# Six norms of one block chain: mean squares kept as four columns with tokens on partitions, and spread back by identity products

## The chip, the cores and the metric

The kernel is one program on one core of a Trainium2 chip. The metric is device time of that core in microseconds (us), the median of several executions; lower is better. One further execution was taken by the hardware profiler, and all rows below come from it.

## What is computed

Two transformer-like blocks run one after the other on a sequence of 512 tokens with 1024 features. All numbers are float32. Around the large products (a recurrent mixer, a dense feed-forward layer, a pooling mixer, a layer of 8 experts, attention, a feed-forward layer with a convolution) stand norms over the features. The two kinds that matter here are:

```
def layer_norm(x, g, b):
    xf = x.astype(jnp.float32)
    mean = jnp.mean(xf, axis=-1, keepdims=True)
    var = jnp.mean(jnp.square(xf - mean), axis=-1, keepdims=True)
    return ((xf - mean) * lax.rsqrt(var + LN_EPS) * g + b).astype(x.dtype)
...
hn = modulate(rms_norm(h, norm1_g[layer]), shift1, scale1)
```

`rms_norm` leaves out the mean and divides by the root of the mean square; `modulate` multiplies by one plus a scale and adds a shift, each one number per feature. Every token thus needs one number, the inverse root of its mean square, by which all its 1024 features are multiplied.

## The kernel before, in words

Activations lie transposed: a tile `[128, 8, 512]` has features on the partitions (8 tiles of 128) and the 512 tokens along the free axis. A sum over features is therefore a sum over partitions, and TensorE does it.

Six norms of this form stand in the program, each run once, each between two large stages that cannot overlap it. Four of them subtract a mean: `ln00` ahead of the dense feed-forward layer, `ln01` ahead of the pooling mixer, the norm ahead of the experts (here `ln10`; its tile is called `sb_moe_squares`), and `ln11` after the experts. Two are root-mean-square norms: `rms1` ahead of attention (`sb_qkv_squares`) and `rms2` ahead of the last layer (`sb_conv_squares`). `ln10` and `ln11` are written in class `Norm`, the other four in class `Entry`.

The steps of one norm are these. VectorE subtracts the mean from each of the 8 tiles (L357, L450). ScalarE squares each tile as it comes (L326, L433). TensorE multiplies the constant matrix `mean` (128 x 128, every entry 1/1024), held as the weights, with each tile of squares as the 512 moving columns, and adds the 8 results in PSUM bank 7 (L314, L425); every partition of the bank then holds the same 512 mean squares. A float32 product shows as two weight loads and two matmul records. In the two root-mean-square norms ScalarE squares five tiles and VectorE adds up the other three, so TensorE has 6 tiles instead of 8 (L314 and L317). ScalarE takes the root over 128 x 512 (L329, L436), VectorE the reciprocal over 128 x 512 (L373, L453), and VectorE multiplies each of the 8 tiles with it (L392, L456, L2031).

Below, "the sums" are the products of L314, L317 and L425, and "the multiplications" those of L392, L456 and L2031.

Two other things lie between these steps. First, `weights()` on ScalarE and VectorE splits the first weights of the next stage in a leading part and a rest (L218 and L225, `sb_hi_...` and `sb_lo_...`; L2321 and L2376 for the experts); in VectorE's program it stands ahead of the reciprocal. Second, `keep_warm` (L559) has TensorE multiply constants with 512 columns, into a bank that nobody reads, while it would otherwise wait. These are called filling products below.

After the multiplications of an `Entry` norm VectorE and ScalarE write for each tile a leading part and a rest, and TensorE starts on the next stage tile by tile (L239 to L241, L2678 to L2680). After `ln10` come the router's products (L2234), whose operands arrive tile by tile from VectorE.

Of the kernel before, what the change touches and what calls it, by code (L numbers as in the profile page):

```python
# [17 lines left out]
ALU = mybir.AluOpType  # L18
# [256 lines left out]
class Entry:  # L275
# [5 lines left out]
    def __init__(self, kernel, ctx, name, src, own, gamma, beta, layer, scale, shift, SQ, R, H, HH=None, HL=None):  # L281
        self.k, self.nc, self.src, self.own, self.SQ, self.R, self.H, self.HH, self.HL = kernel, kernel.nc, src, own, SQ, R, H, HH, HL
        self.gamma, self.beta, self.center = gamma, beta, beta is not None
        self.by, self.plus = (kernel.mod[:, layer, at:at + KT, 0] for at in (scale, shift))
        self.cols = kernel.sb(ctx, name + "_cols", 2, KT)
        self.squares = range(KT if self.center else 5)
        center = self.center
        self.pe_m = kernel.marks(name + "_pe", ["mean"] * center + ["var"])
# [13 lines left out]
    def tensor(self, pe, idle=None):  # L302
        ps, src, SQ, mean = self.k.ps, self.src, self.SQ, self.k.con("mean")
        if self.center:
            for x, part in enumerate((src[:, 6, :], src[:, 7, :], SQ[:, 2, :], SQ[:, 0, :])):
                if x == 2:
                    pe.wait_ge(self.pool_m.sem, self.pool_m.at("s45"))
                if x == 3:
                    pe.wait_ge(self.dve_m.sem, self.dve_m.at("s03"))
                last = pe.matmul(ps[:, 6, :], mean, part, start=(x == 0), stop=(x == 3))  # L310
            last.then_inc(*self.pe_m.did("mean"))
        for k in self.squares:
            pe.wait_ge(self.act_m.sem, self.act_m.at(f"q{k}"))
            last = pe.matmul(ps[:, 7, :], mean, SQ[:, k, :], start=(k == 0), stop=(k == KT - 1))  # L314
        if not self.center:
            pe.wait_ge(self.dve_m.sem, self.dve_m.at("s57"))
            last = pe.matmul(ps[:, 7, :], mean, SQ[:, 7, :], start=False, stop=True)  # L317
        last.then_inc(*self.pe_m.did("var"))
        self.k.keep_warm(pe, *(idle or (5, 7 if self.center else 9)))

    def scalar_sums(self, act, weights):
        S, dve_m, act_m = self.nc.scalar, self.dve_m, self.act_m
        for k in self.squares:
            if self.center:
# [3 lines left out]
        act.wait_ge(self.pe_m.sem, self.pe_m.at("var"))  # L328
        S.activation(self.R[:, :], self.k.ps[:, 7, :], ACT.Sqrt,  # L329
                     bias=self.k.tiny[:, 0:1] if self.center else self.k.tiny[:, 2:3]).then_inc(*act_m.did("root"))  # L330
# [17 lines left out]
    def vector_sums(self, dve, weights):  # L348
# [20 lines left out]
        else:  # L369
            V.tensor_copy(self.cols[:, 1, :], self.plus).then_inc(*dve_m.did("plus"))  # L370
        weights()
        dve.wait_ge(act_m.sem, act_m.at("root"))
        V.reciprocal(R[:, :], R[:, :]).then_inc(*dve_m.did("rec"))  # L373
        dve.wait_ge(dve_m.sem, dve_m.at("rec"))

    def vector(self, dve, weights):
        V, R, src, own, dve_m, act_m = self.nc.vector, self.R, self.src, self.own, self.dve_m, self.act_m
        self.vector_sums(dve, weights)
# [11 lines left out]
        for k in range(KT + 2):  # L390
            if k < KT:
                V.tensor_tensor(own[:, k, :], src[:, k, :], R[:, :], ALU.mult).then_inc(*dve_m.did(f"n{k}"))  # L392
            if k >= 2:
                whole(k - 2)


class Norm:


    def __init__(self, kernel, src, gamma, beta, layer, scale, shift, SQ, R):  # L400
# [3 lines left out]
        self.pe_m, self.act_m, self.dve_m, self.pool_m = (Marks(sem, names, at) for sem, names, at in zip(kernel.norm_sems, (  # L404
            ["mean", "var"], [f"q{k}" for k in tiles] + ["root"] + [f"x{k}" for k in tiles],
            ["s01", "s23", "s03"] + [f"c{k}" for k in tiles] + ["rec"] + [f"n{k}" for k in tiles] + [f"h{k}" for k in tiles],
# [7 lines left out]
    def tensor(self, pe, idle):  # L414
# [8 lines left out]
        for k in range(KT):  # L423
            pe.wait_ge(self.act_m.sem, self.act_m.at(f"q{k}"))
            last = pe.matmul(ps[:, 7, :], mean, SQ[:, k, :], start=(k == 0), stop=(k == KT - 1))  # L425
        last.then_inc(*self.pe_m.did("var"))
        self.k.keep_warm(pe, 5, idle)

    def scalar(self, act, weights):
# [5 lines left out]
        act.wait_ge(self.pe_m.sem, self.pe_m.at("var"))  # L435
        S.activation(self.R[:, :], self.k.ps[:, 7, :], ACT.Sqrt, bias=self.k.tiny[:, 0:1]).then_inc(*act_m.did("root"))  # L436
        for k in range(KT):
# [4 lines left out]
    def vector(self, dve, weights):  # L442
# [9 lines left out]
        dve.wait_ge(act_m.sem, act_m.at("root"))  # L452
        V.reciprocal(R[:, :], R[:, :]).then_inc(*dve_m.did("rec"))  # L453
        dve.wait_ge(dve_m.sem, dve_m.at("rec"))
        for k in range(KT):
            V.tensor_tensor(src[:, k, :], src[:, k, :], R[:, :], ALU.mult).then_inc(*dve_m.did(f"n{k}"))  # L456
        mod = self.k.mod
# [51 lines left out]
class Kernel:  # L509
# [46 lines left out]
    def keep_warm(self, pe, bank, products):  # L556

        for _ in range(products):
            pe.matmul(self.ps[:, bank, :], self.con("ones"), self.cst[:, 0:BANK], start=True, stop=True)  # L559

    def build(self):
# [1207 lines left out]
    def norm(self, name, src, gamma, beta, layer, scale, shift):  # L1769

        with ExitStack() as st:
            SQ, R = self.sb(st, name + "sq", KT, SEQ), self.sb(st, name + "r", SEQ)
            whole = Norm(self, src, gamma, beta, layer, scale, shift, SQ, R)
            with self.nc.Block() as block:
# [4 lines left out]
                @block.tensor  # L1779
                def _(pe):  # L1780
                    whole.tensor(pe, 14)

# [179 lines left out]
    def pool(self):  # L1962
# [11 lines left out]
        with ExitStack() as st:  # L1974
# [10 lines left out]
            with nc.Block() as block:  # L1985
# [25 lines left out]
                def _(pe):  # L2011
                    enter.tensor(pe, (0, 18))
                    pe.wait_ge(s_w, 16)
# [11 lines left out]
                def _(dve):  # L2025
# [4 lines left out]
                    for k in order:  # L2030
                        V.tensor_tensor(X[:, k, :], X[:, k, :], enter.R[:, :], ALU.mult).then_inc(*dve_m.did(f"n{k}"))  # L2031
                    dve.wait_ge(s_zero, 2)
# [50 lines left out]
    def experts(self):  # L2083
# [37 lines left out]
        with ExitStack() as st:  # L2121
# [39 lines left out]
            with nc.Block() as block:  # L2161
# [47 lines left out]
                def _(pe):  # L2209
# [19 lines left out]
                    pe.wait_ge(s_rc, 80)  # L2229
                    pe.matmul(ps[:, 6, 0:P], self.con("ones"), before[:, :], start=True, stop=True).then_inc(s_number, 1)  # L2230
                    self.keep_warm(pe, 5, 3)
# [141 lines left out]
                def _(dve):  # L2373
# [24 lines left out]
                    dve.wait_ge(s_number, 1)  # L2398
                    V.tensor_copy(number, ps[:, 6, 0:P]).then_inc(*did("number"))
                    dve.wait_ge(s_l, 1)  # L2400
# [933 lines left out]
```

## Time and profile before

| | us |
|---|---|
| median of 3 executions | 3071.47 |
| lowest and highest | 3071.23 and 3075.93 |
| the profiled execution, span from first to last instruction | 3074.5 |

The profiled execution has no time of its own beside its span; the span is 3.0 us (0.1%) above the median. The page of the profile gives each engine's busy time and share of the span. The other views list the instructions in order of time, by line of the kernel with first and last start, or by stretches of the span with the granted TensorE clock (1.00 is 2.4 GHz, 0.50 is 1.2 GHz; a value between them says for what part of the stretch each level was granted). PE is TensorE's matmul, PEld its weight load, DVE VectorE, ACT ScalarE.

### The profile page before, as it was taken

The page shows a single profiled execution, that of the slowest core. Times are in us where ns is not written, and L with a number is a line of the kernel's source. Part 1 is how long each engine was busy: PE and PEld are TensorE (multiplying, and loading weights), DVE is VectorE, ACT ScalarE, POOL GpSimd, SP SyncE. Part 2 cuts the span into 40 slices and gives each one's busy share as a digit, 9 for nine tenths or more (in the row PEclk, how much of TensorE's full clock was granted, in tenths as well). Part 3 has the DMA queues.
Part 4 walks back from the last instruction along what each step waited for, and adds up shares of the span by engine and source line. Part 5 has one row for each costly group of instructions (what it writes and reads, how often), then busy time and mean ns, then how long its engine had stood idle before and what let it go on. Part 6 is the DMA issues. An engine that isn't in the chain of part 4 may idle for free. (4 is left out here: it accounts for less than half of the span.)

```text
span 3074.5 us, 62779 instructions
## 1 busy us (share of the span) xinstructions
PE 2849.5 (93%) x26731; PEld 2327.5 (76%) x26731; DVE 1897.6 (62%) x3016; ACT 1430.8 (47%) x2197; POOL 526.5 (17%) x482
## 2 busy tenths in 40 slices
PE   7899899999989899999889999999979977999999
PEld 2795677777778568887559999999956744678877
DVE  4842565555565348755778888888864256466652
ACT  1213555565554242221347777777744346343331
POOL 1004345555551110000010000000010045100000
PEclk9999999999999999999999999999999989999999
DMA  5454000000000276655249999999923210222222
GB/s 207 175 197 137 27 21 21 21 21 21 4 3 4 101 266 265 271 193 186 86 175 423 361 370 366 372 368 367 370 89 105 87 36 19 97 70 96 96 96 82
DMA packets 73843, 482.11 MB, mean 157 GB/s; under 512 B 11107, under 2 KB 13027, under 8 KB 32144
## 3 DMA queue, kind: packets, MB, share of 16 engines
q1 hardware_dynamic: 59360, 418.48, 36.1%
q0 software_dynamic: 11952, 51.91, 4.6%
q10 hardware_dynamic: 2304, 8.39, 0.7%
q8 instruction: 180, 2.95, 0.4%
q14 instruction: 47, 0.39, 0.0%
HBM read 457.20 MB, written 34.13 MB: 160 GB/s over the span
## 5 line engine op out<-in xcount | busy, mean ns | idle before, releaser
L2376 DVE TENSOR_TENSOR sb_moe_w_lo<-w_ring,sb_moe_w_hi 128x1408 fp32r<-128x1408 f32 (+1 forms) x132 | 255.2, 1934 | 70.2 <-ACT sb_moe_w_hi L2321 68.1
L2224 PE MATMUL ps<-sb_moe_w_hi,sb_x_feat_lo 128*128 128x352 f32 x832 | 273.3, 329 | 5.7 <-DVE sb_moe_w_lo L2376 5.1
L2226 PE MATMUL ps<-sb_moe_w_hi,sb_x_feat_hi 128*128 128x352 f32 x832 | 267.6, 322 | 0.0
L2225 PE MATMUL ps<-sb_moe_w_lo,sb_x_feat_hi 128*128 128x352 f32 x832 | 266.9, 321 | 0.0
L2321 ACT ACTIVATE sb_moe_w_hi<-w_ring 128x2816 fp32r<-128x2816 f32 x80 | 204.3, 2554 | 3.0 <-DMA w_ring<-w_moe_up 2.2
L2224 PE MATMUL ps<-sb_moe_w_hi,sb_hid_feat_lo 128*128 128x256 f32 x572 | 163.2, 285 | 3.9 <-DVE sb_hid_feat_lo L2507 3.9
L2224 PEld LDWEIGHTS ps<-sb_moe_w_hi,sb_x_feat_lo 128*128 128x128 f32 x832 | 156.1, 188 | 12.3 <-issue 11.7
L2226 PE MATMUL ps<-sb_moe_w_hi,sb_hid_feat_hi 128*128 128x256 f32 x572 | 161.8, 283 | 0.0
L2225 PE MATMUL ps<-sb_moe_w_lo,sb_hid_feat_hi 128*128 128x256 f32 x572 | 161.8, 283 | 0.0
L2225 PEld LDWEIGHTS ps<-sb_moe_w_lo,sb_x_feat_hi 128*128 128x128 f32 x832 | 156.9, 189 | 0.0
L2226 PEld LDWEIGHTS ps<-sb_moe_w_hi,sb_x_feat_hi 128*128 128x128 f32 x832 | 156.1, 188 | 0.0
L1405 PE MATMUL ps<-sb_tb,w_ring 64*64 64x64 f32 x3840 | 140.3, 219 | 16.9 <-ACT sb_tb L1570 15.6
L1661 DVE STREAM_TRANSPOSE sb_tb<-sb_tb 128x128 f32<-128x128 f32 x384 | 103.2, 294 | 81.1 <-ACT sb_tb L1570 80.7
L1405 PEld LDWEIGHTS ps<-sb_tb,w_ring 64*64 64x64 f32 x3840 | 125.2, 135 | 31.1 <-ACT sb_tb L1570 23.8
L239 PE MATMUL ps<-sb_ffn_features,sb_hi_ffn 128*128 128x512 f32 x352 | 140.8, 400 | 5.7 <-DVE sb_ffn_features L388 3.1
L1570 ACT ACTIVATE sb_tb<-ps 128x128 f32<-128x128 f32 x480 | 116.2, 277 | 62.9 <-PE ps L1417 61.0
L239 PE MATMUL ps<-sb_conv_hl,sb_hi_conv 128*128 128x512 f32 x352 | 140.4, 399 | 4.2 <-DVE sb_conv_hl L388 4.1
L241 PE MATMUL ps<-sb_conv_hh,sb_hi_conv 128*128 128x512 f32 x352 | 140.4, 399 | 0.0
L240 PE MATMUL ps<-sb_conv_hh,sb_lo_conv 128*128 128x512 f32 x352 | 138.6, 394 | 0.0
L241 PE MATMUL ps<-sb_ffn_features,sb_hi_ffn 128*128 128x512 f32 x352 | 138.5, 393 | 0.0
L240 PE MATMUL ps<-sb_ffn_features,sb_lo_ffn 128*128 128x512 f32 x352 | 138.1, 392 | 0.0
L1664 DVE TENSOR_TENSOR sb_xs<-ps,sb_mask_level 128x128 f32<-128x128 f32 x480 | 112.4, 270 | 41.3 <-PE ps L1405 40.9
(540 smaller groups left out, 7729.6 us busy)
## 6 DMA issues: line engine op xcount, KB each, us to landing
w_ring<-w_moe_up SPq DMA_DIRECT2D x67, 1408.0 KB, 8.5
sb_hm<-w_ada SPq DMA_DIRECT2D x48, 1024.0 KB, 7.1
w_ring<-w_ffn SPq DMA_DIRECT2D x22, 1024.0 KB, 4.8
w_ring<-w_up SPq DMA_DIRECT2D x22, 1024.0 KB, 4.8
sb_b_again<-w_moe_up SPq DMA_DIRECT2D x13, 1408.0 KB, 8.7
sb_hm<-w_moe_up SPq DMA_DIRECT2D x13, 1408.0 KB, 8.3
sb_t_again<-w_moe_up SPq DMA_DIRECT2D x13, 1408.0 KB, 7.7
w_ring<-w_moe_down SPq DMA_DIRECT2D x13, 1408.0 KB, 7.7
```

The lines of the kernel that those rows point to most:

```text
L239: pe.matmul(out, w_hi[:, at:at + P], lo(k), start=(k == 0), stop=False)
L240: pe.matmul(out, w_lo[:, at:at + P], hi(k), start=False, stop=False)
L241: last = pe.matmul(out, w_hi[:, at:at + P], hi(k), start=False, stop=(k == KT - 1))
L1405: last = pe.matmul(ps[hh, i, d * CH:(d + 1) * CH], M[hh, d, 0, :], tb[hh, d, 0, :], start=True, stop=True)
L1570: S.activation(TB[:, s, i, :, int(lev == LAST), :], ps[:, i, 256:384].rearrange("p (d n) -> p d n", d=2), ACT.Copy).then_inc(*act_f.did("t ...
L1661: V.transpose(TB[:, s, i, :, 1, :], TB[:, s, i, :, 0, :]).then_inc(*dve_f.did(x))
L1664: V.tensor_tensor(Xs[:, i], ps[:, i, 0:P].rearrange("p (d n) -> p d n", d=2), mL[:, lev + 1, :, :], ALU.mult).then_inc(*dve_f.did("x" + x[ ...
L2224: pe.matmul(out, x_lo, w_hi, start=first, stop=False)
L2225: pe.matmul(out, x_hi, w_lo, start=False, stop=False)
L2226: return pe.matmul(out, x_hi, w_hi, start=False, stop=end)
L2321: S.activation(WH[:, s, :], raw[r], ACT.Copy).then_inc(rounded[s], 1)
L2376: return V.tensor_tensor(WL[:, s, w], raw[raw_at(c, i)[0]][:, w], WH[:, s, w].bitcast(F32), ALU.subtract)
```

## The change

The squares and the constant change places in the sums. Each tile of squares is cut in four pieces of 128 tokens; each piece is loaded as weights, and two columns of the constant `mean` move. The result has tokens on the partitions: bank 7 holds 128 x 4 mean squares (each twice). The root and the reciprocal then work on 128 x 4. To get the numbers back along the free axis, TensorE loads each of the four columns, repeated 128 times, as weights and moves the identity matrix; the result, 128 x 512 with equal rows, goes into bank 6, and VectorE multiplies with bank 6 where it multiplied with an SBUF tile. Between the sums and this spreading stand two filling products and a wait for the reciprocal; the remaining filling products follow it. In the two root-mean-square norms `weights()` on VectorE moves behind the reciprocal.

```diff
         for k in self.squares:
             pe.wait_ge(self.act_m.sem, self.act_m.at(f"q{k}"))
-            last = pe.matmul(ps[:, 7, :], mean, SQ[:, k, :], start=(k == 0), stop=(k == KT - 1))
+            last = self.k.token_sums(pe, SQ[:, k, :], k == 0, k == KT - 1)
...
         last.then_inc(*self.pe_m.did("var"))
-        self.k.keep_warm(pe, *(idle or (5, 7 if self.center else 9)))
+        bank, products = idle or (5, 5)
+        self.k.keep_warm(pe, bank, 2)
+        pe.wait_ge(self.dve_m.sem, self.dve_m.at("rec"))
+        self.k.token_spread(pe, self.R).then_inc(*self.pe_m.did("wide"))
+        self.k.keep_warm(pe, bank, products)
...
-        S.activation(self.R[:, :], self.k.ps[:, 7, :], ACT.Sqrt,
+        S.activation(self.R[:, 0:TT], self.k.token_means(), ACT.Sqrt,
...
-        weights()
+        if self.center:
+            weights()
         dve.wait_ge(act_m.sem, act_m.at("root"))
-        V.reciprocal(R[:, :], R[:, :]).then_inc(*dve_m.did("rec"))
-        dve.wait_ge(dve_m.sem, dve_m.at("rec"))
+        V.reciprocal(R[:, 0:TT], R[:, 0:TT]).then_inc(*dve_m.did("rec"))
+        if not self.center:
+            weights()
+        dve.wait_ge(self.pe_m.sem, self.pe_m.at("wide"))
...
-                V.tensor_tensor(own[:, k, :], src[:, k, :], R[:, :], ALU.mult).then_inc(*dve_m.did(f"n{k}"))
+                V.tensor_tensor(own[:, k, :], src[:, k, :], self.k.ps[:, 6, :], ALU.mult).then_inc(*dve_m.did(f"n{k}"))
...
+    def token_sums(self, pe, squares, first, end):
+
+        for t in range(TT):
+            last = pe.matmul(self.ps[:, 7, 2 * t:2 * t + 2], squares[:, t * P:(t + 1) * P], self.con("mean", 0, 2),
+                             start=first and t == 0, stop=end and t == TT - 1)
+        return last
+
+    def token_means(self):
+
+        return self.ps[:, 7, 0:2 * TT].rearrange("p (t n) -> p t n", n=2)[:, :, 0]
+
+    def token_spread(self, pe, column):
+
+        for t in range(TT):
+            last = pe.matmul(self.ps[:, 6, t * P:(t + 1) * P], column[:, t:t + 1].broadcast_to([P, P]), self.con("id"), start=True, stop=True)
+        return last
...
-                    whole.tensor(pe, 14)
+                    whole.tensor(pe, 10)
...
-                    enter.tensor(pe, (0, 18))
+                    enter.tensor(pe, (0, 14))
```

The same edits stand in class `Norm`, where `weights()` keeps its place ahead of the reciprocal. In the router's stage one product and the copy of it go from bank 6 to bank 7.

TensorE in `ln00`, from the last products of the mean to the first of the feed-forward layer; `sb_ffn_squares` are the squares, `sb_consts` the constants. Before:

```order
L310 MATMUL ps<-sb_ffn_squares,sb_consts 128x512 x2
L314 MATMUL ps<-sb_ffn_squares,sb_consts 128x512 x8
L559 MATMUL ps<-sb_consts 128x512 x7
L239 MATMUL ps<-sb_ffn_features,sb_hi_ffn 128x512
L240 MATMUL ps<-sb_ffn_features,sb_lo_ffn 128x512
```

The same place in the changed kernel, whose line numbers are shifted (L574 is the sum, L569 the filling, L585 the spreading):

```order
L310 MATMUL ps<-sb_ffn_squares,sb_consts 128x512 x2
L574 MATMUL ps<-sb_consts,sb_ffn_squares 128x2 x32
L569 MATMUL ps<-sb_consts 128x512 x2
L585 MATMUL ps<-sb_consts,sb_ffn_squares 128x128 x4
L569 MATMUL ps<-sb_consts 128x512 x5
L239 MATMUL ps<-sb_ffn_features,sb_hi_ffn 128x512
L240 MATMUL ps<-sb_ffn_features,sb_lo_ffn 128x512
```

Eight products of 512 columns became 32 of two columns, and four products of 128 columns stand behind two filling products.

VectorE in `rms1`, from the column copies to the first multiplications (`sb_lo_qkv` is the rest of the first weights, `sb_hm` the normed tile). Before:

```order
L364 TENSOR_TENSOR sb_rms_cols<-sb_params,sb_mod 128x8
L370 COPY sb_rms_cols<-sb_mod 128x8
L225 TENSOR_TENSOR sb_lo_qkv<-w_ring,sb_hi_qkv 128x2048
L373 RECIPROCAL sb_qkv_squares<-sb_qkv_squares 128x512
L392 TENSOR_TENSOR sb_hm<-sb_x,sb_qkv_squares 128x512 x3
```

The same place in the changed kernel:

```order
L368 TENSOR_TENSOR sb_rms_cols<-sb_params,sb_mod 128x8
L374 COPY sb_rms_cols<-sb_mod 128x8
L378 RECIPROCAL sb_qkv_squares<-sb_qkv_squares 128x4
L225 TENSOR_TENSOR sb_lo_qkv<-w_ring,sb_hi_qkv 128x2048
L399 TENSOR_TENSOR sb_hm<-sb_x,ps 128x512 x3
```

The reciprocal is 128 x 4 and stands ahead of the weights' rest, and the multiplications read PSUM.

## Rows read from the trace of the kernel before

**Rows 1.** The page: span, and part 1, busy time of each engine.
```profile
span 3074.5 us, 62779 instructions
...
PE 2849.5 (93%) x26731; PEld 2327.5 (76%) x26731; DVE 1897.6 (62%) x3016; ACT 1430.8 (47%) x2197; POOL 526.5 (17%) x482
```
**Rows 2.** Timeline, first filling products of five norms, one root: start, length, engine, line.
```profile
1083.86 6.17 PE L559 MATMUL ps<-sb_consts 128*128 128x512 f32 x14
...
1084.06 0.69 ACT L329 ACTIVATE sb_ffn_squares<-ps,sb_tiny 128x512 f32<-128x512 f32 x1 [1.24 <-PE ps L314]
...
1506.78 15.61 PE L559 MATMUL ps<-sb_consts 128*128 128x512 f32 x36
...
1559.73 1.88 PE L559 MATMUL ps<-sb_consts 128*128 128x512 f32 x4
...
2314.79 7.89 PE L559 MATMUL ps<-sb_consts 128*128 128x512 f32 x18
...
2686.53 7.89 PE L559 MATMUL ps<-sb_consts 128*128 128x512 f32 x18
```
**Rows 3.** By line, the multiplications: ns min/median/max, first and last start in us.
```profile
L392 DVE TENSOR_TENSOR sb_t<-sb_t,sb_ffn_squares x8: 683/684/691, 1088.4 to 1097.5; 128x512 f32<-128x512 f32 x8
L392 DVE TENSOR_TENSOR sb_hm<-sb_x,sb_qkv_squares x8: 681/685/692, 2321.2 to 2330.2; 128x512 f32<-128x512 f32 x8
L392 DVE TENSOR_TENSOR sb_hm_again<-sb_x,sb_conv_squares x8: 683/684/693, 2694.0 to 2702.9; 128x512 f32<-128x512 f32 x8
...
L2031 DVE TENSOR_TENSOR sb_x<-sb_x,sb_pool_squares x8: 684/686/692, 1511.1 to 1515.3; 128x512 f32<-128x512 f32 x8
...
L456 DVE TENSOR_TENSOR sb_t_again<-sb_t_again,sb_moe_squares x8: 681/682/691, 1565.7 to 1570.0; 128x512 f32<-128x512 f32 x8
```
**Rows 4.** By line, the sums of `ln00` and `rms1`, and the mean's subtraction from PSUM.
```profile
L314 PE MATMUL ps<-sb_ffn_squares,sb_consts x16: 592/592/697, 1076.9 to 1083.4; 128*128 128x512 f32 x16
...
L314 PE MATMUL ps<-sb_qkv_squares,sb_consts x10: 592/592/697, 2309.5 to 2313.5; 128*128 128x512 f32 x10
...
L357 DVE TENSOR_TENSOR sb_t<-sb_t,ps x8: 677/680/689, 1075.5 to 1079.7; 128x512 f32<-128x512 f32 x8
```
**Rows 5.** Groups by line, two reciprocals: busy us, mean ns of one, idle before.
```profile
L373 DVE RECIPROCAL sb_conv_squares<-sb_conv_squares 128x512 f32<-128x512 f32 x1 | 3.3, 3347 | 0.0
...
L2493 DVE RECIPROCAL sb_rmx<-sb_rmx 128x4 f32<-128x4 f32 x1 | 0.2, 181 | 0.0
```
**Rows 6.** Timeline of TensorE around two runs of two-column products (L745).
```profile
168.03 3.70 PE L745 MATMUL ps<-sb_consts,sb_ada_row 128*128 128x2 f32 x32
171.59 0.67 PE L712 MATMUL ps<-sb_xk_lo,w_ring_parts 128*128 128x384 f32 x1
...
223.11 4.12 PE L745 MATMUL ps<-sb_consts,sb_ada_row 128*128 128x2 f32 x32
227.09 0.67 PE L712 MATMUL ps<-sb_xk_lo,w_ring_parts 128*128 128x384 f32 x1
```
**Rows 7.** The same places by stretches: length, PE, PEld, DVE, ACT, POOL, PEclk, DMA.
```profile
170.00:172.00 2.00, 2.00 (x16) 2.00 (x17) 0.23 (x2) 0.00 (x0) 0.00 (x0) 0.87 0.04 8
...
174.00:176.00 2.00, 2.00 (x11) 2.00 (x10) 1.84 (x3) 0.00 (x0) 0.14 (x1) 0.78 1.04 324
...
226.00:228.00 2.00, 2.00 (x10) 2.00 (x10) 0.74 (x2) 0.00 (x0) 0.00 (x0) 0.52 0.00 0
...
232.00:234.00 2.00, 2.00 (x10) 2.00 (x10) 0.00 (x0) 0.00 (x0) 0.00 (x0) 0.77 0.97 349
```
**Rows 8.** Timelines: products of 128 and 512 columns at either clock, and the router's.
```profile
1571.16 8.60 PE L2234 MATMUL ps<-sb_hm,sb_rw 128*8 128x512 f32 x16 [6.76 <-DVE sb_hm L460]
...
1587.67 3.46 PE L559 MATMUL ps<-sb_consts 128*128 128x512 f32 x4
...
1590.92 7.55 PE L2269 MATMUL ps<-sb_y_rows_out,sb_t_again 128*128 128x128 f32 x64
```
**Rows 9.** One stretch, L2937 alone (products of 128 columns): length, PE, PEld, PEclk, DMA.
```profile
2604.00:2605.80 1.80, 1.65 (x8) 1.77 (x8) 0.50 0.00 0
```

More of the change, by code:

```diff
@@ L287, in __init__ @@
         center = self.center
-        self.pe_m = kernel.marks(name + "_pe", ["mean"] * center + ["var"])
+        self.pe_m = kernel.marks(name + "_pe", ["mean"] * center + ["var", "wide"])
         self.pool_m = kernel.marks(name + "_pool", ["s45"] * center)
@@ L313, in tensor @@
             pe.wait_ge(self.act_m.sem, self.act_m.at(f"q{k}"))
-            last = pe.matmul(ps[:, 7, :], mean, SQ[:, k, :], start=(k == 0), stop=(k == KT - 1))
+            last = self.k.token_sums(pe, SQ[:, k, :], k == 0, k == KT - 1)
         if not self.center:
             pe.wait_ge(self.dve_m.sem, self.dve_m.at("s57"))
-            last = pe.matmul(ps[:, 7, :], mean, SQ[:, 7, :], start=False, stop=True)
+            last = self.k.token_sums(pe, SQ[:, 7, :], False, True)
         last.then_inc(*self.pe_m.did("var"))
-        self.k.keep_warm(pe, *(idle or (5, 7 if self.center else 9)))
+        bank, products = idle or (5, 5)
[3 more added lines that the diff above has]
+        self.k.keep_warm(pe, bank, products)
     def scalar_sums(self, act, weights):
@@ L370, in vector_sums @@
             V.tensor_copy(self.cols[:, 1, :], self.plus).then_inc(*dve_m.did("plus"))
-        weights()
+        if self.center:
+            weights()
         dve.wait_ge(act_m.sem, act_m.at("root"))
-        V.reciprocal(R[:, :], R[:, :]).then_inc(*dve_m.did("rec"))
-        dve.wait_ge(dve_m.sem, dve_m.at("rec"))
+        V.reciprocal(R[:, 0:TT], R[:, 0:TT]).then_inc(*dve_m.did("rec"))
+        if not self.center:
+            weights()
+        dve.wait_ge(self.pe_m.sem, self.pe_m.at("wide"))
     def vector(self, dve, weights):
-        V, R, src, own, dve_m, act_m = self.nc.vector, self.R, self.src, self.own, self.dve_m, self.act_m
+        V, src, own, dve_m, act_m = self.nc.vector, self.src, self.own, self.dve_m, self.act_m
         self.vector_sums(dve, weights)
@@ L404, in __init__ @@
         self.pe_m, self.act_m, self.dve_m, self.pool_m = (Marks(sem, names, at) for sem, names, at in zip(kernel.norm_sems, (
-            ["mean", "var"], [f"q{k}" for k in tiles] + ["root"] + [f"x{k}" for k in tiles],
+            ["mean", "var", "wide"], [f"q{k}" for k in tiles] + ["root"] + [f"x{k}" for k in tiles],
             ["s01", "s23", "s03"] + [f"c{k}" for k in tiles] + ["rec"] + [f"n{k}" for k in tiles] + [f"h{k}" for k in tiles],
@@ L424, in tensor @@
             pe.wait_ge(self.act_m.sem, self.act_m.at(f"q{k}"))
-            last = pe.matmul(ps[:, 7, :], mean, SQ[:, k, :], start=(k == 0), stop=(k == KT - 1))
+            last = self.k.token_sums(pe, SQ[:, k, :], k == 0, k == KT - 1)
         last.then_inc(*self.pe_m.did("var"))
+        self.k.keep_warm(pe, 5, 2)
+        pe.wait_ge(self.dve_m.sem, self.dve_m.at("rec"))
+        self.k.token_spread(pe, self.R).then_inc(*self.pe_m.did("wide"))
         self.k.keep_warm(pe, 5, idle)
@@ L435, in scalar @@
         act.wait_ge(self.pe_m.sem, self.pe_m.at("var"))
-        S.activation(self.R[:, :], self.k.ps[:, 7, :], ACT.Sqrt, bias=self.k.tiny[:, 0:1]).then_inc(*act_m.did("root"))
+        S.activation(self.R[:, 0:TT], self.k.token_means(), ACT.Sqrt, bias=self.k.tiny[:, 0:1]).then_inc(*act_m.did("root"))
         for k in range(KT):
@@ L452, in vector @@
         dve.wait_ge(act_m.sem, act_m.at("root"))
-        V.reciprocal(R[:, :], R[:, :]).then_inc(*dve_m.did("rec"))
-        dve.wait_ge(dve_m.sem, dve_m.at("rec"))
+        V.reciprocal(R[:, 0:TT], R[:, 0:TT]).then_inc(*dve_m.did("rec"))
+        dve.wait_ge(self.pe_m.sem, self.pe_m.at("wide"))
         for k in range(KT):
-            V.tensor_tensor(src[:, k, :], src[:, k, :], R[:, :], ALU.mult).then_inc(*dve_m.did(f"n{k}"))
+            V.tensor_tensor(src[:, k, :], src[:, k, :], ps[:, 6, :], ALU.mult).then_inc(*dve_m.did(f"n{k}"))
         mod = self.k.mod
@@ L2030, in _ @@
                     for k in order:
-                        V.tensor_tensor(X[:, k, :], X[:, k, :], enter.R[:, :], ALU.mult).then_inc(*dve_m.did(f"n{k}"))
+                        V.tensor_tensor(X[:, k, :], X[:, k, :], ps[:, 6, :], ALU.mult).then_inc(*dve_m.did(f"n{k}"))
                     dve.wait_ge(s_zero, 2)
@@ L2229, in _ @@
                     pe.wait_ge(s_rc, 80)
-                    pe.matmul(ps[:, 6, 0:P], self.con("ones"), before[:, :], start=True, stop=True).then_inc(s_number, 1)
+                    pe.matmul(ps[:, 7, 0:P], self.con("ones"), before[:, :], start=True, stop=True).then_inc(s_number, 1)
                     self.keep_warm(pe, 5, 3)
@@ L2398, in _ @@
                     dve.wait_ge(s_number, 1)
-                    V.tensor_copy(number, ps[:, 6, 0:P]).then_inc(*did("number"))
+                    V.tensor_copy(number, ps[:, 7, 0:P]).then_inc(*did("number"))
                     dve.wait_ge(s_l, 1)
```

## The prediction

> **What bounds the kernel now.** The page comes first: TensorE is busy 93% of the span [rows 1], so the large stages are TensorE's, and the other 7% lie in places where it waits or is given filling products. The filling counts as busy, so the share hides the norms. The timeline shows them: in `ln00` the last sum ends and the filling begins at 1083.86 [rows 2], and VectorE's multiplications begin at 1088.4 [rows 3]. Between the two, TensorE does nothing that is used. A norm is thus a chain of single steps: sums, root, reciprocal, multiplications, and nothing of the next stage's products can start before its end. What this chain gains or loses, the kernel gains or loses.
>
> From the end of the sums to the first multiplication it takes, by rows 2 and 3: 4.5 us in `ln00` (1083.86 to 1088.4), 4.3 in `ln01` (1506.78 to 1511.1), 6.0 in `ln10` (1559.73 to 1565.7, where the weights' rest stands ahead of the reciprocal), 6.4 in `rms1` (2314.79 to 2321.2) and 7.5 in `rms2` (2686.53 to 2694.0). `ln11` repeats `ln01`, and I give it the same 4.3. The part ahead of that, from the first sum to the last, is 7.0 us in `ln00` (1076.9 to 1083.86) and 5.3 in `rms1` (2309.5 to 2314.79) [rows 2, 4]; the other norms of each kind repeat these.
>
> **What is removed.** The reciprocal falls from 3.35 us to the 0.18 of the one on 128 x 4 [rows 5]: 3.2 us in each of six norms, on the chain. The root took 0.69 [rows 2]; on 128 x 4 it costs between nothing and that, and as will be seen it lies under the two filling products, so either end gives the same time. The multiplications read PSUM instead of SBUF: 680 ns for the subtraction that reads PSUM against 684 [rows 3, 4], so nothing in either direction.
>
> **What is added: the spreading.** Before it come two filling products, and it waits for them as well as for the reciprocal. Four records of 512 columns at the high clock are 4 x 0.434 = 1.7 us (36 in 15.61, [rows 2]). The spreading is four float32 products, eight records of 128 columns: 64 of these took 7.55 us [rows 8], 0.118 each, so 0.94. With 0.2 us for the hand-over (the root began 0.2 after the sums, [rows 2]) the new tail is 1.7 + 0.9 + 0.2 = 2.9 us at the high clock, and root and reciprocal, under a microsecond together, are hidden under the 1.7. Against 4.3 to 4.5 that would be a gain.
>
> **What is added: the new sums.** They are 8 records of two columns for each tile of squares: 64 in a norm with mean, 48 in the others. The same form stands in the trace (L745): 32 of them from 168.03 to 171.59 [rows 6], 0.11 us each. At that price 64 take 7.1 us and 48 take 5.3, as long as the old sums. At the high clock this edit costs nothing.
>
> But the clock does not stay high under them. At 168.03 a run of such products follows dense work; TensorE is busy without a gap (2.00 of 2.00), and yet the granted clock falls: 0.87 over 170 to 172 puts the fall at 171.5, 3.5 us after the first [rows 6, 7]. The second run begins at 223.11 and the clock falls at 226.1, 3.0 us after [rows 6, 7]. After the dense products resume it comes back 3.3 us later (171.59 to 174.9) and 5.8 us later (227.09 to 232.9) [rows 6, 7]. The old sums kept the clock, as they were dense; the new ones last 5 to 7 us even at the high clock, longer than either run took to lose it.
>
> The Trainium skill says of this, in TensorE: Matmul & The Clock Gate, section "What's actually happening", that the gate is set by how busy the engine has recently been, and that half rate is the state of an idle engine. Taken at its word, an engine that works without a gap keeps 2.4 GHz; the two runs contradict that for two-column products. By that rule rival (1) below would come true.
>
> At the low clock the price is that of a weight load of 128 columns. The trace has no two-column run that lies there whole; the nearest is L2937, 8 loads in 1.77 us at 0.50 [rows 9], 0.22 each, twice the 0.11. The bounds are 0.11 (the load does not care) and 0.22; I take 0.22, since it is measured on the same load.
>
> When does the clock fall? Behind dense work after 3.0 and 3.5 us. Here a pause of over a microsecond precedes (the mean's subtraction begins 1.4 us before the first sum, 1075.5 to 1076.9, [rows 4]), so I take 2.6, between 3.25 and 3.25 less that 1.4. Then 24 records pass at 0.11, and 40 remain: 2.6 + 40 x 0.22 = 11.4 us against 7.0, that is **4.4 us more** in each norm with mean. In the root-mean-square norms 24 remain: 2.6 + 5.3 = 7.9 against 5.3, **2.6 more**.
>
> The tail then starts at the low clock. The two filling products take 3.4 us (four records in 3.46, [rows 8]). With the clock back after the middle of 3.3 and 5.8 us, 4.55 [rows 6, 7], another 1.15 us holds five of the eight spreading records, and three at 0.118 make 0.35: 3.4 + 1.15 + 0.35 + 0.2 = **5.1 us**, instead of 2.9.
>
> **The sum.** `ln00`: 4.4 + 5.1 - 4.5 = +5.0. `ln01` and `ln11`: 4.4 + 5.1 - 4.3 = +5.2 each. `ln10`: 4.4 + 5.1 - 6.0 = +3.5, less 1.6: the router's 16 records took 8.60 us because they began at the low clock, against 16 x 0.434 = 6.9 [rows 2, 8]; the filling now follows the spreading, 4.3 us of five products, and ends shortly before them. `rms1`: 2.6 + 5.1 - 6.4 = +1.3. `rms2`: 2.6 + 5.1 - 7.5 = +0.2. In these two the weights' rest, behind the reciprocal, lies beside TensorE's tail. Together 5.0 + 10.4 + 1.9 + 1.3 + 0.2 = **+18.8 us**. The profiled execution would go from 3074.5 to 3093.3; it lies 3.0 above the median, so the median goes from 3071.5 to **3090.3**.
>
> At nothing I cost the five filling products that now follow the spreading: they end some 4 us into the multiplications, perhaps a microsecond after the first tile is ready, but VectorE needs 9 us for the eight tiles (1088.4 to 1097.5, [rows 3]), and TensorE catches up meanwhile. If it did not, this would be a microsecond in three or four norms. The bank swap in the router's stage moves no work.
>
> **The rivals.** (1) The clock stays high. For it: TensorE has no gap. Against it: both runs of rows 6. Then the tail is 2.9: `ln00` -1.6, `ln01` and `ln11` -1.4 each; `ln10`, where the reciprocal waits for the weights, 3.35 out and 0.18 + 0.94 + 0.4 in, -1.8, and -1.6 at the router; in the `rms` norms the chain runs over root, reciprocal and weights' rest, where 3.2 goes out and 0.3 of hand-overs comes in, -2.9 each. Together -13.6: 3058. It holds if the clock falls in none of the six; one norm that loses it costs about six microseconds of this, and from three on the kernel is slower.
>
> (2) The clock falls but two-column products keep 0.11. Sums +0, tail 3.4 + 0.9 + 0.2 = 4.5: `ln00` 0, `ln01` and `ln11` +0.2 each, `ln10` -1.5 - 1.6, `rms1` -1.9, `rms2` -2.9: -7.5, so 3064. Against it: L2937 [rows 9]. The Trainium skill, in the same page, section "LDWEIGHTS (loading the stationary operand)", prices a load as its columns divided by 1.2 GHz, 0.107 us for 128 at either level; by it, this rival would hold. The loads at 0.50 speak against it, with 0.22 us.
>
> (3) The clock is low from the first sum, because of the pause: 64 x 0.22 = 14.1, 48 x 0.22 = 10.6, so 2.7 us more in each of six norms: +35, 3106. For it: the pause. Against it: before the pause stand dense products of the mean, and the old sums ran at the high clock throughout.
>
> **Numbers.** My forecast's own range: fall after 3.5 us instead of 2.6 takes off 5 us, the return after 3.3 us another 3.6, giving +10; a fall at the early end, 1.9, adds 4 and the late return 2, giving +25, and a mix with (3) in one or two norms +30. So 3081 to 3101, with chance 0.74. Rival (3) 0.08, rival (1) 0.08, rival (2) 0.06; 0.04 is left for partial cases near no change. A change under 0.2%, 6 us, is about what a measurement of this kernel can't tell from none. Faster: rivals (1) and (2), 0.13 after their edges; same 0.05; slower 0.82. The range that leaves out no more than 2 in 10 is 3075 to 3103.
>
> **What would show it.** Right: in each norm the granted clock drops to 0.50 two to four microseconds after the first two-column product; the sums last 10 to 12 us with mean and about 8 without; spacing 0.22 behind the fall; the filling products at 0.86 each record; the multiplications start 5 us after the sums; the reciprocal is near 0.2 us. Wrong: PEclk at 1.00 through the sums, or a spacing that stays at 0.11, which would turn the sign.

## The result, and the profile after

| | before | changed |
|---|---|---|
| median, us | 3073.7 (4 runs, 3071.2 to 3077.7) | 3092.6 (4 runs, 3089.8 to 3098.0) |
| ratio, 95% interval | | 1.0061 (1.0043 to 1.0080) |
| span of the profiled execution, us | 3074.5 | 3096.3 |

The changed kernel is slower by 0.6%, 18.9 us between the medians and 21.8 between the two spans. (The stretch ahead of `ln00`, whose program is the same in all kernels here, ends between 1072.7 and 1080.8 us in the profiled executions, so a few microseconds between two spans say nothing.) The page of the changed kernel, its span and the row of TensorE:

```profile
span 3096.3 us, 63379 instructions
...
PE 2888.6 (93%) x27031; PEld 2386.5 (77%) x27031; DVE 1878.2 (61%) x3016; ACT 1427.3 (46%) x2197; POOL 527.7 (17%) x482
```

Against [rows 1] VectorE has 19 us less work, and TensorE is busy 39 us more with 300 records more: its busy share is the same 93%, and it is the share that hides the loss. The loss shows in the timeline, first of `ln00` (sums L574, filling L569, spreading L585, root L333, reciprocal L378, multiplications L399), the rows that answer to [rows 2 to 4]:

```profile
1078.24 12.07 PE L574 MATMUL ps<-sb_consts,sb_ffn_squares 128*128 128x2 f32 x64 [1.44 <-ACT sb_ffn_squares L330]
1090.17 3.76 PE L569 MATMUL ps<-sb_consts 128*128 128x512 f32 x4
...
1090.35 0.26 ACT L333 ACTIVATE sb_ffn_squares<-ps,sb_tiny 128x4 f32<-128x4 f32 x1 [6.18 <-PE ps L574]
1090.64 0.18 DVE L378 RECIPROCAL sb_ffn_squares<-sb_ffn_squares 128x4 f32<-128x4 f32 x1 [4.15 <-ACT sb_ffn_squares L333]
...
1093.72 1.11 PE L585 MATMUL ps<-sb_consts,sb_ffn_squares 128*128 128x128 f32 x8
...
1094.88 1.28 DVE L399 TENSOR_TENSOR sb_t<-sb_t,ps 128x512 f32<-128x512 f32 x2 [4.05 <-PE ps L585]
```

Root and reciprocal have shrunk to 0.26 and 0.18 us, as they should; both are over at 1090.82. The number they make then waits 2.9 us, since two filling products (four records) take from 1090.17 to 1093.72. And the sums, which took 7.0 us, take 11.9. The same rows of `ln01` and `rms1`, and the router's products behind `ln10`:

```profile
1503.03 13.47 PE L574 MATMUL ps<-sb_consts,sb_pool_squares 128*128 128x2 f32 x64 [1.44 <-ACT sb_pool_squares L330]
1516.36 3.76 PE L569 MATMUL ps<-sb_consts 128*128 128x512 f32 x4
...
1587.67 7.03 PE L2261 MATMUL ps<-sb_hm,sb_rw 128*8 128x512 f32 x16 [0.90 <-DVE sb_hm L470]
...
2330.00 7.81 PE L574 MATMUL ps<-sb_consts,sb_qkv_squares 128*128 128x2 f32 x48 [0.96 <-ACT sb_qkv_squares L330]
2337.68 3.76 PE L569 MATMUL ps<-sb_consts 128*128 128x512 f32 x4
```

Why the sums are slow shows by stretches, cut where the granted clock fell, with the sums' instructions alone (columns: length; PE busy and its records; PEld; PEclk; DMA). First `ln00`, whole rows; then those of `ln01` and `rms1` without PEld:

```profile
1078.24:1080.18 1.94, 1.94 (x18) 1.94 (x18) 1.00 1.04 435
1080.18:1090.17 9.99, 9.99 (x49) 9.99 (x48) 0.50 1.02 385
```

```profile
1503.03:1503.44 0.41, 0.41 (x4) 1.00 0.00 0
1503.44:1516.36 12.92, 12.92 (x62) 0.50 0.00 0
...
2330.00:2332.88 2.88, 2.88 (x26) 1.00 0.82 296
2332.88:2337.68 4.80, 4.80 (x24) 0.50 1.01 389
```

TensorE has no gap in either kind of stretch (busy time equals length). At 1.00 a record takes 1.94 / 18 = 0.11 us, at 0.50 it takes 9.99 / 49 = 0.20. The clock fell in all six norms, 0.4 to 2.9 us after the first sum, and came back only behind the sums, under the filling products or the spreading. By line, the weight loads of `ln00`, which lie at both levels (ns min/median/max):

```profile
L574 PEld LDWEIGHTS ps<-sb_consts,sb_ffn_squares x64: 186/333/333, 1078.2 to 1089.9; 128*128 128x128 f32 x64
```

Read for every norm from such rows, against those of the kernel before (in us; "sums" from the first sum to the first filling product, "tail" from there to the first multiplication):

| | sums before, after | tail before, after | change | forecast |
|---|---|---|---|---|
| `ln00` | 7.0, 11.9 | 4.5, 4.7 | +5.1 | +5.0 |
| `ln01` | 7.0, 13.3 | 4.3, 4.9 | +7.0 | +5.2 |
| `ln10` | 7.0, 12.9 | 6.0, 5.3 | +5.3 | +3.5 |
| `ln11` | 7.0, 12.2 | 4.3, 4.5 | +5.4 | +5.2 |
| `rms1` | 5.3, 7.7 | 6.4, 5.5 | +1.5 | +1.3 |
| `rms2` | 5.3, 8.2 | 7.5, 5.0 | +0.5 | +0.2 |

The norms cost 24.8 us instead of 20.4, and the router's products take 7.03 us instead of 8.60 [rows 8], -1.6 as forecast: 23.2 instead of 18.8. Of the 21.8 between the spans, +1.4 lies ahead of `ln00`, -3.2 in the dense feed-forward layer (from the first multiplication of `ln00` to the first sum of `ln01`), and +0.4 in the other stages.

### The profile page after: what moved, and what is told of

Its sections match the earlier page's. It is cut to its first block and busy times, and to the rows that moved or that the text cites. A ratio compares the mean times of both kernels' runs of the same rounds, so it can differ in the third digit from the quotient of the medians.

```text
span 3096.3 us, 63379 instructions
## 1 busy us (share of the span) xinstructions
PE 2888.6 (93%) x27031; PEld 2386.5 (77%) x27031; DVE 1878.2 (61%) x3016; ACT 1427.3 (46%) x2197; POOL 527.7 (17%) x482
## 5 line engine op out<-in xcount | busy, mean ns | idle before, releaser
L2251 PEld LDWEIGHTS ps<-sb_moe_w_hi,sb_x_feat_lo 128*128 128x128 f32 x832 | 156.1, 188 | 12.9 <-issue 12.0
```

The lines of the kernel that those rows point to most:

```text
L2251: pe.matmul(out, x_lo, w_hi, start=first, stop=False)
```

## The experiments

The theory: under two-column products back to back the clock falls, and then TensorE's work in the norm runs at half pace until the clock returns; the shorter reciprocal is sound. Rivals: the sums' loads are slow in themselves (A); the pause ahead of the sums does it (B); the filling ahead of the spreading is the price (C); the spreading or the multiplications from PSUM are (D). All ratios are to the kernel before on the same chip, with 95% intervals.

**128 columns instead of two.** The same number of products, the same loads and order; the constant is 128 columns wide, and its results lie accordingly further apart in bank 7.

```diff
-            last = pe.matmul(self.ps[:, 7, 2 * t:2 * t + 2], squares[:, t * P:(t + 1) * P], self.con("mean", 0, 2),
+            last = pe.matmul(self.ps[:, 7, t * P:(t + 1) * P], squares[:, t * P:(t + 1) * P], self.con("mean"),
...
-        return self.ps[:, 7, 0:2 * TT].rearrange("p (t n) -> p t n", n=2)[:, :, 0]
+        return self.ps[:, 7, :].rearrange("p (t n) -> p t n", n=P)[:, :, 0]
```

> The token sums of the changed kernel multiply by all 128 columns of the constant mean instead of two; number of products, weight loads, filling and spreading stay. Theory (the loss is the clock, which falls because the engine does little but load two-column products): granted clock 1.00 through the sums of all six norms; the sums take 64 x 0.118 = 7.6 us with mean and 5.7 us without; sums' end to first multiplication 2.9 us; against the kernel before ln00 -1.0, ln01 and ln11 -0.8 each, ln10 -2.8 with the router, the two root-mean-square norms -2.5 each: -10.4 in all, about 3063. Rival A (loads of freshly written squares, or the way the sums are laid out in PSUM, are slow in themselves): the spacing stays near 0.21 us and the time at 3093 or above. Rival B (the pause of 1.4 us ahead of the sums brings the clock down): the clock falls as in the changed kernel, 0.4 to 2.9 us after the first product, and the time stays at 3090 to 3096.

Measured: 3057.8 us, ratio 0.9943 (0.9931 to 0.9955), 17 us faster than before by the ratio. By stretches, the sums of all six norms (all engines' columns):

```profile
1077.36:1084.61 7.25, 7.25 (x65) 7.25 (x65) 5.08 (x10) 5.94 (x8) 4.63 (x10) 1.00 1.02 422
1496.67:1505.55 8.88, 8.88 (x65) 8.88 (x66) 3.79 (x9) 5.42 (x8) 0.00 (x0) 0.81 0.00 0
1551.11:1558.36 7.25, 7.25 (x65) 7.25 (x65) 4.11 (x7) 6.57 (x8) 0.00 (x0) 1.00 1.00 422
2283.72:2290.97 7.25, 7.25 (x65) 7.25 (x65) 3.47 (x6) 5.42 (x8) 0.00 (x0) 1.00 0.01 2
2303.29:2308.75 5.46, 5.46 (x49) 5.46 (x49) 2.85 (x7) 3.21 (x5) 0.00 (x0) 1.00 0.90 342
2672.08:2677.54 5.46, 5.46 (x48) 5.46 (x49) 2.78 (x7) 2.27 (x5) 2.44 (x1) 1.00 0.94 329
```

PEclk is 1.00 in five of six, a record takes 7.25 / 64 = 0.113 us, and the sums are done in 7.25 where two columns needed 11.9 to 13.3: 64 times as many columns, in less time. Rival A falls: the loads and the squares are the same. The layout in PSUM changes with the width, but with the old layout too a record took 0.11 us as long as the clock was at 1.00 (18 in 1.94 above), so the layout does not make the products slow. That it has no part in the fall of the clock was not tested apart from the width. In `ln01` the clock did fall, 0.4 us in, but it came back under the sums:

```profile
1496.67:1497.08 0.41, 0.41 (x3) 0.41 (x4) 0.99 0.00 0
1497.08:1500.48 3.40, 3.40 (x18) 3.40 (x17) 0.50 0.00 0
1500.48:1505.55 5.07, 5.07 (x47) 5.04 (x45) 1.00 0.00 0
```

This may be rival B's share, the pauses around the mean; if so, they brought the clock down for a moment and did not keep it there. The gain is larger than the expected 10.4, which held 8.8 for the norms and 1.6 for the router. In the trace the six norms, each from its first sum to its first multiplication, take 61.1 us against 71.4, so 10.4 less, and the router's products 1.6 less. Another 2.1 us lie in the dense feed-forward layer (409.3 us from the first multiplication of `ln00` to the first sum of `ln01`, against 411.4) and 2.4 between the first multiplication of `rms2` and the end (378.2 against 380.6); what made the 2.4 is not settled.

**Without the two filling products ahead of the spreading.**

```diff
-        self.k.keep_warm(pe, bank, 2)
         pe.wait_ge(self.dve_m.sem, self.dve_m.at("rec"))
```

> The changed kernel without the two filling products that stand between the sums and the spreading. Theory (clock): the sums stay at 10 to 13.3 us; the spreading, at the low clock, starts 0.9 us after the sums and takes 8 x 0.22 = 1.8 us, so the first multiplication comes 2.8 us after them instead of 4.7 to 5.3: 2.2 us less in each of six norms, 3080; up to 1 us per norm is given back because the clock returns later. Rival C (the filling ahead of the spreading is what the change costs, the sums are not): the time falls back to that of the kernel before or under it, 3074 or less.

Measured: 3081.5 us, 1.0024 (1.0015 to 1.0033). From the timeline of `ln00`, sums, spreading and first multiplications:

```profile
1072.75 12.24 PE L572 MATMUL ps<-sb_consts,sb_ffn_squares 128*128 128x2 f32 x64 [1.44 <-ACT sb_ffn_squares L329]
1085.56 2.08 PE L583 MATMUL ps<-sb_consts,sb_ffn_squares 128*128 128x128 f32 x8 [0.56 <-DVE sb_ffn_squares L377]
...
1087.68 1.89 DVE L398 TENSOR_TENSOR sb_t<-sb_t,ps 128x512 f32<-128x512 f32 x3 [2.17 <-PE ps L583]
```

The tail is 2.7 us (from 1084.99, the end of the last sum, to 1087.68), the spreading 2.08 at the low clock, and the sums are as long as ever. Some 11 us of the loss go, the rest stays: the filling products are a part of the price, and C alone is not the cause.

**Both edits.**

> Both edits of the two runs above: 128 columns in the sums, no filling between sums and spreading. Theory (clock): the clock stays at 1.00 through the sums; the tail is 0.2 + 0.26 + 0.2 + 0.18 + 0.2 + 0.94 + 0.2 = 2.2 us instead of 2.9 in the four norms with mean; in the two others the weights' rest (2.26 us behind the reciprocal) sets the end and 0.2 at most is won: about 3 us under the run with 128 columns alone, 3060. If the short gap of TensorE while root and reciprocal run were enough to bring the clock down, the next stages would begin at 0.50 and the gain would be lost, 3063 to 3070.

Measured: 3052.4 us, 0.9931 (0.9919 to 0.9944), 21 us faster than before; 5.4 below the first run where 3 were expected. In the traces 4.4 lie in the norms, 1.6 of them because in `ln01` the clock did not fall this time. In `ln00`, the sums' stretch and the multiplications:

```profile
1072.83:1080.08 7.25, 7.25 (x64) 7.22 (x64) 1.00 1.02 422
...
1082.43 1.88 DVE L398 TENSOR_TENSOR sb_t<-sb_t,ps 128x512 f32<-128x512 f32 x3 [1.25 <-PE ps L583]
```

The tail is 2.35 us instead of 4.5. TensorE's gap of a microsecond while root and reciprocal run did not cost the clock there. In `ln10` the clock fell 0.4 us into the sums (1542.6) and came back under them (1546.0). This is the fastest kernel of the study, beside the one with the pause filled (below).

**The old sums, turned into columns afterwards.** Dense sums and the root on 128 x 512 as before; then the turning, the small reciprocal and the spreading. The edit's core:

```diff
-            last = self.k.token_sums(pe, SQ[:, k, :], k == 0, k == KT - 1)
+            last = pe.matmul(ps[:, 7, :], mean, SQ[:, k, :], start=(k == 0), stop=(k == KT - 1))
...
+            last = pe.matmul(self.ps[:, 7, 2 * t:2 * t + 2], rows[:, t * P:(t + 1) * P], self.con("id", 0, 2), start=True, stop=True)
...
-        V.reciprocal(R[:, 0:TT], R[:, 0:TT]).then_inc(*dve_m.did("rec"))
+        V.reciprocal(R[:, 0:TT], self.k.token_means()).then_inc(*dve_m.did("rec"))
```

> The sums of the kernel before (dense products of 512 columns with mean as weights), the root on 128 x 512, then its rows turned to columns by four float32 products (eight records of two columns), the reciprocal on 128 x 4 and the spreading as in the changed kernel; one filling product ahead of the turning. Theory (clock; the small reciprocal and the spreading are sound, the sums in two-column products are the loss): clock 1.00 throughout; sums 7.0 and 5.3 us as before; tail 0.9 (root, beside the filling) + 0.2 + 0.9 (turning) + 0.2 + 0.18 + 0.2 + 0.94 + 0.2 = 3.7 us against 4.5, 4.3, 4.3, 6.0, 6.4 and 7.5: about -7 to -10 in all, 3064 to 3067. Rival D (the spreading or the multiplications from PSUM are the loss): the time lies above that of the kernel before.

Measured: 3064.1 us, 0.9963 (0.9950 to 0.9976). Timeline of `ln00`, whose sums end at 1080.60: root, turning, reciprocal, spreading, multiplications:

```profile
1080.80 0.69 ACT L335 ACTIVATE sb_ffn_squares<-ps,sb_tiny 128x512 f32<-128x512 f32 x1 [1.24 <-PE ps L314]
1081.54 1.05 PE L578 MATMUL ps<-sb_consts,sb_ffn_squares 128*128 128x2 f32 x8
1082.63 0.18 DVE L380 RECIPROCAL sb_ffn_squares<-ps 128x4 f32<-128x4 f32 x1 [0.75 <-PE ps L578]
1082.86 1.16 PE L595 MATMUL ps<-sb_consts,sb_ffn_squares 128*128 128x128 f32 x8 [0.27 <-DVE sb_ffn_squares L380]
...
1084.06 1.88 DVE L401 TENSOR_TENSOR sb_t<-sb_t,ps 128x512 f32<-128x512 f32 x3 [1.25 <-PE ps L595]
```

The tail is 3.5 us instead of 4.5, with 3.7 expected. In the two root-mean-square norms it is 4.9 and 5.5, above the 3.7, since the weights' rest (2.26 us behind the reciprocal) ends last there; it was 6.4 and 7.5. D falls: reciprocal on columns, spreading and PSUM operand win on their own, once the sums are dense again. Eight two-column records in 1.05 us do no harm here.

**Dense products between the sums, two columns kept.** A second way to give TensorE more columns, this time by adding work.

```diff
             last = self.k.token_sums(pe, SQ[:, k, :], k == 0, k == KT - 1)
+            if k % 2 and k < KT - 1:
+                self.k.keep_warm(pe, 5, 1)
```

> The changed kernel, two-column sums kept, with one more filling product of 512 columns (two records, 0.87 us at the high clock) behind the second, fourth and sixth tile's sums in the norms with mean (second and fourth in the others): sixteen products more in all, and nothing taken out. Theory (the two-column products are slow only because little else runs and the clock falls): the clock stays at 1.00 or falls later; two-column products keep 0.11 us; sums 7.1 + 3 x 0.87 = 9.7 us with mean and 7.0 without, instead of 11.9 to 13.3 and 7.7 to 8.2; the tail falls from 5 to 2.9 us; against the kernel before +1.1 (ln00), +1.3 twice, -0.7 (ln10), -1.2 twice: 3074 to 3078, some 15 us faster than the changed kernel although it does more. Rival (two-column products of float32 are slow in themselves, or it is the pause alone): each added product costs 0.9 to 1.7 us, 14 to 27 us in all, 3106 to 3120.

Measured: 3113.5 us, 1.0134 (1.0115 to 1.0154). The expectation missed and the rival's number held: the clock fell in all six norms all the same, and the added products cost 1.3 us each on the mean (21 us for sixteen), up to double where the clock was low. What the trace does show is the pace: in `ln00`, the first and the second sixteen two-column records:

```profile
1074.66:1076.47 1.81, 1.80 (x16) 1.81 (x16) 1.00 1.07 446
1078.15:1081.42 3.27, 3.27 (x16) 3.27 (x15) 0.50 0.99 405
```

The records are of one form, and the clock is not the same. Whether dense work between them could keep it was left open, so one run more had a filling product behind every tile's sums (`if k < KT - 1`).

> As the run before with dense products in between, but one filling product behind every tile's sums instead of every second: seven in a norm with mean, five in the others, 38 in all instead of 16. There the clock fell in all six norms in spite of them, and the reason of the clock was left unshown. Theory (the two-column products hold their 0.11 us as long as the clock is granted, and enough dense work between them keeps it): granted clock 1.00 in the sums; 64 x 0.113 + 7 x 0.87 = 13.3 us with mean, 9.8 without; tail 2.9 us; against the kernel before +4.7 (ln00), +4.9 twice, +2.9 (ln10), +1.6 twice: about 3093, 20 us faster than with 16 added products. Rival (two-column products pull the clock down whatever stands between them): 22 products more at 1.7 us each, about 3150.

Measured: 3131.9 us (3118 to 3152 over its runs), 1.0195 (1.0162 to 1.0228), between the two expectations, and the trace says why. In `ln01` and `rms1` the clock held, in the other four it fell. By stretches, the sums' instructions alone, `ln00` behind the fall, `ln01` and `rms1`:

```profile
1077.32:1099.38 22.06, 11.80 (x56) 13.28 (x55) 0.50 1.02 351
1514.04:1527.22 13.18, 7.56 (x64) 8.27 (x64) 1.00 0.01 1
...
2360.89:2370.56 9.67, 5.66 (x48) 6.16 (x48) 1.00 0.94 361
```

`ln00` and `ln01` run the same sequence of instructions in the same execution. One takes 23.9 us (1075.48 to 1099.38), the other 13.2, what was expected with the clock held (13.3). At 1.00 a two-column record takes 7.56 / 64 = 0.12 us, at 0.50 it takes 11.80 / 56 = 0.21. So these products are not slow in themselves: they are slow when the clock is low. Why the clock held in two norms and not in four stays open.

**The pause filled, in the changed kernel and in the fastest one.** One filling product between the mean's products and the first sum.

```diff
             last.then_inc(*self.pe_m.did("mean"))
+            self.k.keep_warm(pe, 5, 1)
```

> The changed kernel with one filling product (0.87 us) in the pause between the mean's products and the first sum of the four norms with mean. The prediction let the fall come 2.6 us after the first sum, because of that pause; measured were 0.2 to 2.9 us. Theory (the pause brings the fall forward): in the norms with mean the fall comes 3 us or more after the first sum; sums 1 us shorter in each, 3086 to 3090. Rival (two-column products alone set it): falls as before, 3091 to 3094.

Measured: 3087.0 us, 1.0036 (1.0024 to 1.0049). The stretches to the fall and behind it, in the norms with mean:

```profile
1075.16:1078.02 2.86, 2.86 (x26) 2.86 (x26) 1.00 1.02 428
1078.02:1086.26 8.24, 8.24 (x40) 8.24 (x40) 0.50 1.02 390
1500.72:1504.70 3.98, 3.98 (x36) 3.98 (x36) 1.00 0.00 0
...
1558.48:1562.72 4.24, 4.24 (x38) 4.24 (x39) 1.00 0.99 422
...
2294.39:2296.58 2.19, 2.19 (x20) 2.19 (x20) 1.00 0.00 0
```

The clock falls 2.9, 4.0, 4.2 and 2.2 us after the first sum, 3.3 on the mean; in the changed kernel it was 1.9, 0.4, 0.9 and 1.7, on the mean 1.2. In the run without filling ahead of the spreading, where pause and sums are those of the changed kernel, the same four falls came after 1.8, 0.2, 0.3 and 2.4 us, again 1.2 on the mean. So the pause does bring the fall forward, by some 2 us on the mean of these few norms, and the time goes down as expected; the intervals of the two ratios just overlap, and the falls scatter by as much as the effect. The fall itself stays in all six norms: the pause is not its cause.

> 128 columns in the sums, no filling between sums and spreading, and one filling product (0.87 us) in the pause of 1.4 us between the mean's products and the first sum of the four norms with mean. Theory (the low stretch that remained at the start of one norm's sums comes from the pauses around the mean): no fall within a norm; at most 1.6 us less than without that product where such a fall happened, 3050 to 3053. Rival: the pause does not matter, the same time within 0.1%; if the product delayed the sums, 1 to 2 us more.

Measured: 3057.9 us, 0.9935 (0.9922 to 0.9949), the same ratio as without the product within the intervals, and above the expected 3050 to 3053. No fall lies within the sums of any norm, but the time that this could save (1.6 us in a norm) is below what the runs tell apart, and `ln10`, which had the fall before, could save nothing: from the first sum to the first multiplication it takes 11.0 us with the fall and 11.3 without, as the weights' rest ends last there, ahead of the reciprocal.

**More filling in the kernel before.** Does part of the fast kernels' gain come from filling products that now reach the next stage?

```diff
-        self.k.keep_warm(pe, *(idle or (5, 7 if self.center else 9)))
+        self.k.keep_warm(pe, *(idle or (5, 9 if self.center else 12)))
...
-                    self.keep_warm(pe, 5, 3)
+                    self.keep_warm(pe, 5, 10)
```

> The kernel before with more filling products behind its sums and nothing else: 9 instead of 7 in the norms with mean, 12 instead of 9 in the root-mean-square norms, 10 instead of 3 in the router's stage, so that the filling reaches the first product of the next stage. Theory (part of what the run with 128 columns won beyond its expectation comes from filling products that now end where the next stage begins, so that its first products no longer meet the low clock): the falls at 1093.1, 1567.5 and 2697.3 go; 1.5 us each in two stages and 1.6 at the router, 3068 to 3069. Rival E (the new place of the filling wins nothing, all of it is the shorter reciprocal): 3072 to 3074, no difference.

Measured: 3071.4 us, 0.9989 (0.9980 to 0.9998), 3.4 us of the expected 4.6. The three falls are gone; the stretches behind `ln00` and `rms2`, in the kernel before and then, counted from the same multiplication, with more filling (PE, PEclk, DMA):

```profile
1091.00:1100.00 9.00, 6.85 (x19) 0.81 1.02 305
2696.00:2705.00 9.00, 6.64 (x18) 0.81 0.00 0
```

```profile
1086.85:1095.85 9.00, 6.48 (x21) 1.00 1.00 308
2690.79:2699.79 9.00, 6.70 (x22) 1.00 0.01 2
```

The router's products take 7.03 us instead of 8.60, 1.6 us to be seen in the trace. The two other stages do not show their 1.5: from the first sum of `rms2` to the end it is 392.8 us against 393.2, and in the stretches shown TensorE starts about as many records at either clock (19 and 21, 18 and 22) and waits for the rest of the time, as VectorE writes their operands tile by tile. Of the 5.2 us between the two spans, 4.2 lie ahead of `ln00`, where the kernels do not differ. The filling thus explains a few microseconds at most of the 17 to 21.

## Why the prediction came true, and where its terms were off

- **The clock falls under two-column products.** Shown. It fell in all six norms of the changed kernel and of the runs that kept two columns without dense work behind every tile; with 128 columns, and nothing else changed but the place of the results in the bank, the sums stayed at 1.00 in five norms of six and the kernel turned from 19 us slower to 17 faster. Rival (1), with the clock up, was forecast at 3058; the run with 128 columns, in which the clock stays up by another means, gave 3057.8; that the two agree so closely is chance, as the gains differ (13.6 forecast, 15.5 between the medians). The Trainium skill, TensorE: Matmul & The Clock Gate, section "What's actually happening", sets the clock by how busy the engine has been; the trace has TensorE busy 9.99 of 9.99 us at 0.50, so here an engine that was busy without a gap lost the clock.
- **When it falls.** Mis-sized: forecast 2.6 us after the first sum, measured 0.4 to 2.9 and 1.7 on the mean of six. It falls up to 2.2 us earlier in the norms with mean, and there the prediction's own signs fail: a fall after two to four us is seen in the two root-mean-square norms alone, and three of the four sums with mean last longer than 10 to 12 us. This term makes most of the 4.4 us by which the norms cost more than the forecast. The run with the pause filled points to the pause: I had given it 0.65 us (3.25 to 2.6), and it is worth about 2 on the mean of four norms.
- **The pace at the low clock.** Forecast 0.22 us a record, measured 0.20 to 0.21 (49 records in 9.99, 62 in 12.92). Rival (2), with 0.11 at either level, falls. The Trainium skill, TensorE: Matmul & The Clock Gate, section "LDWEIGHTS (loading the stationary operand)", prices a load at its columns divided by 1.2 GHz; by that estimate 128 columns take 0.107 us. The trace agrees at the high clock, where load and product together take 0.11 us, and not at the low one, with 0.20.
- **The tail.** Forecast 5.1 us, measured 4.5 to 5.5, on the mean 5.0; the clock comes back 3.2 to 5.4 us after the sums, with 4.55 forecast. That root, reciprocal and the PSUM operand cost nothing on this path holds: both small steps end under the filling (in `ln00` at 1090.82 of 1093.72), and the multiplications take 680 ns where they took 684 [rows 3].
- **The router, and the root-mean-square norms.** -1.6, +1.5 and +0.5, against -1.6, +1.3 and +0.2.
- **The total.** +18.8 forecast, +18.9 between the medians. That it fits to 0.1 us is luck, and better than the steps: the norms and the router cost 23.2 in the trace, and 3.2 came back in the dense feed-forward layer, which I had put at nothing. There the kernel before has low stretches and the changed one none (mean granted clock over the stage, first the kernel before, then the changed one):

```profile
1091.71:1497.00 405.29, 393.18 (x1782) 0.99 0.59 224
```

```profile
1098.57:1497.00 398.43, 386.43 (x1778) 1.00 0.59 223
```

Of the three low stretches before, the first (from 1093.1) costs nothing: counted from the first multiplication, the stage's 25th product record starts after 13.0 us in both kernels. So the five filling products behind the spreading, put at nothing, do cost nothing here: the first product starts 0.4 us later for them, and that is made up by then. The second (1110.1 to 1113.5) costs 1.7 us: the 101st record starts after 34.7 and 33.1. Why the stage has fewer low stretches after the change is not settled: with more filling in the kernel before the first was gone, and there were three all the same.

## What to carry to other kernels

A reduction on TensorE that is turned so that its result has few columns does not get shorter by it when the loads set the pace, as they seem to here (0.11 us a record with two columns and with 128), and it can lose the clock for itself and for what follows: look at the granted clock over that stretch, not at the busy share. When the same result can be had with more columns at the same pace (here 128 instead of two, 0.113 us a record instead of 0.11), take these. And the gain of a shorter step is real only if nothing is queued ahead of the next one: two filling products hid root and reciprocal, and held the spreading back, at the low clock by 2 us in each norm.

## What the runs showed of the hardware

- One sequence of instructions, in one execution, ran at both levels: 13.2 us in one norm at 1.00 and 23.9 in another at 0.50, with eight two-column records and one dense product in turn. Over its runs that kernel's time spread by 34 us, where the kernel before spread by 11.
- A float32 product with 128 moving columns takes hardly longer than one with two: 0.113 and 0.11 us a record, at the high clock, each behind a load of its own.
- A dense product put in to hold the clock can cost double: with it fallen, one filling product takes 1.7 us instead of 0.87, and in no norm did such products bring it back within the sums.
